# Expert rows of a PEER layer: one gather of u and v together, or two gathers, with u two tiles ahead

### What does this kernel compute?

```python
eidx = ...   # (tokens, 8 heads, 16 picks), rows of 16384 experts
gate = jax.nn.softmax(sc, axis=-1)

def chunk(args):
    xc, ec, gc = args
    act = jnp.einsum('cd,chkd->chk', xc, expert_u[ec])
    w = gc * jax.nn.gelu(act)
    return jnp.einsum('chk,chkd->cd', w, expert_v[ec])
```

### Which lines change?

The host passes `expert_u` and `expert_v` as two tensors, and each has 8 slots of its own, in the same memory as before. Each tile is gathered by two indirect DMAs of 128 rows of 4 KB. GpSimd issues u of tile n+2 and then v of tile n. A u slot is gathered into again after VectorE's dot product of its tile, a v slot after TensorE's addition. The last tile is like the others, and its own indices are gone. All arithmetic stays as it is.

```diff
-        raw = at("raw", 0, [P, NB, 2, D])
+        raw_u = at("raw_u", 0, [P, NB, D])
+        raw_v = at("raw_v", 32, [P, NB, D])
...
-            for n in range(SLOTS):
+            def gather_u(n):
                 p, k = divmod(n, TOPK)
                 if k == 0:
                     pool.wait_ge(s_eidx, p + 1)
                 if n >= NB:
 
+                    pool.wait_ge(s_dot, n - NB + 1)
+                index = bass.IndirectOffsetOnAxis(ap=eidx[:, p, k:k + 1], axis=0)
+                nc.gpsimd.indirect_dma_start(raw_u[:, n % NB, :], None, expert_u, index).then_inc(s_got_u[n % NB], 16)
+
+            def gather_v(n):
+                p, k = divmod(n, TOPK)
+                if n >= NB:
+
                     pool.wait_ge(s_y, n - NB + 1)
-                if n < SLOTS - 1:
-                    index = bass.IndirectOffsetOnAxis(ap=eidx[:, p, k:k + 1], axis=0)
-                    nc.gpsimd.indirect_dma_start(raw[:, n % NB].rearrange("p a d -> p (a d)"), None, expert_uv, index
-                                                 ).then_inc(s_got[n % NB], 16)
-                    continue
...
+                index = bass.IndirectOffsetOnAxis(ap=eidx[:, p, k:k + 1], axis=0)
+                nc.gpsimd.indirect_dma_start(raw_v[:, n % NB, :], None, expert_v, index).then_inc(s_got_v[n % NB], 16)
+
+            for n in range(AHEAD):
+                gather_u(n)
+            for n in range(SLOTS):
+                if n + AHEAD < SLOTS:
+                    gather_u(n + AHEAD)
+                gather_v(n)
...
-                dve.wait_ge(s_got[n % NB], 16 * (n // NB + 1))
-                v.scalar_tensor_tensor(raw[:, n % NB, 0, :], raw[:, n % NB, 0, :], 1.0,
+                dve.wait_ge(s_got_u[n % NB], 16 * (n // NB + 1))
+                v.scalar_tensor_tensor(raw_u[:, n % NB, :], raw_u[:, n % NB, :], 1.0,
...
-                pe.wait_ge(*((s_last_v, 16) if n == SLOTS - 1 else (s_got[n % NB], 16 * (n // NB + 1))))
+                pe.wait_ge(s_got_v[n % NB], 16 * (n // NB + 1))
```

More of the change, by code:

```diff
@@ L77 @@
 NB = 8
+AHEAD = 2
 LATE_ADA = (6, 9, 12, 15)
@@ L85, in build @@
           k_upT, v_up, w_group, pool_scale, keys, pool_band, rope_k, rope_q, ident_in, token_in, place_in, iota_in, fold_in,
-          expert_uv, out):
+          expert_u, expert_v, out):
     base = (nc.sbuf_base + 31) // 32 * 32
@@ L178, in build @@
         eidx = at("eidx", 75, [P, RPAIRS, TOPK], U32)
-        last_idx = at("last_idx", 75.5, [P, 2], U32)
         junk = at("junk", 76, [P, HALF])
@@ L280, in build @@
         s_gate = sem("gates_ready")
-        s_last_v = sem("last_v_gathered")
-        s_got = [sem(f"expert_gathered{i}") for i in range(NB)]
+        s_got_u = [sem(f"expert_u_gathered{i}") for i in range(NB)]
+        s_got_v = [sem(f"expert_v_gathered{i}") for i in range(NB)]
         s_dot = sem("expert_dot")
@@ L359, in _ @@
                 if n >= NB:
-                    pool.wait_ge(s_y, n - NB + 1)
-                if n < SLOTS - 1:
-                    index = bass.IndirectOffsetOnAxis(ap=eidx[:, p, k:k + 1], axis=0)
-                    nc.gpsimd.indirect_dma_start(raw[:, n % NB].rearrange("p a d -> p (a d)"), None, expert_uv, index
-                                                 ).then_inc(s_got[n % NB], 16)
-                    continue
[L368 to L372, removed]
+                    pool.wait_ge(s_dot, n - NB + 1)
[4 more added lines that the diff above has]
+                if n >= NB:
+                    pool.wait_ge(s_y, n - NB + 1)
+                index = bass.IndirectOffsetOnAxis(ap=eidx[:, p, k:k + 1], axis=0)
[6 more added lines that the diff above has]
+                gather_v(n)
         @block.scalar
@@ L755, in route @@
                                        ).then_inc(s_eidx, 1)
[L756 to L761, removed]
             def gates(p):
@@ L1027, in expert @@
                 pe.wait_ge(s_wd, n + 1)
-                pe.wait_ge(*((s_last_v, 16) if n == SLOTS - 1 else (s_got[n % NB], 16 * (n // NB + 1))))
+                pe.wait_ge(s_got_v[n % NB], 16 * (n // NB + 1))
                 for e in range(2):
-                    last = matmul(bank[0][tiles[e], :], wd[:, n % NWD, :], raw[:, n % NB, 1, halves[e]],
+                    last = matmul(bank[0][tiles[e], :], wd[:, n % NWD, :], raw_v[:, n % NB, halves[e]],
                                   n == 0, n == SLOTS - 1)
@@ L1108 @@
         "fold": np.tile(np.eye(TOK, dtype=f), (2, 2)),
-        "expert_uv": np.concatenate([a["expert_u"][0], a["expert_v"][0]], -1),
+        "expert_u": a["expert_u"][0], "expert_v": a["expert_v"][0],
     }
@@ L1131 @@
              "lat_w", "q_up", "k_upT", "v_up", "w_group", "pool_scale", "keys", "pool_band", "rope_k", "rope_q",
-             "ident", "token", "place", "iota", "fold", "expert_uv")
+             "ident", "token", "place", "iota", "fold", "expert_u", "expert_v")
     nc = bacc.Bacc("TRN2", target_bir_lowering=False, num_devices=1)
```

### What does the profiler show before the change?

The page is one execution under the profiler, slowest core; times in us unless marked ns, Lnnn a source line. Parts: engine busy times, 40 slices in busy tenths (PEclk is TensorE's granted clock), DMA queues, the critical chain, the costliest instruction groups (busy, mean ns, idle before and its releaser), DMA issues.

```text
span 399.3 us, 3107 instructions; the slowest of 8 cores (392.3 to 399.3 us)
## 1 busy us (share of the span) xinstructions
PE 261.5 (65%) x972; PEld 107.1 (27%) x972; DVE 218.3 (55%) x463; ACT 104.8 (26%) x290; POOL 81.1 (20%) x81
## 2 busy tenths in 40 slices
PE   2229969969999975788242755837565185666664
PEld 2229869435424321344000100101100020100011
DVE  0956331685729279243179966894346943344334
ACT  3040120200311221133214322253321443222324
POOL 5000001000000000004231633425323154322200
PEclk9999756969657999599655855567555576555556
DMA  7999989999993999999999999999999999999991
GB/s 185 324 335 341 314 227 328 337 351 346 339 349 121 361 310 332 349 341 348 340 346 344 332 312 346 345 341 346 335 346 338 336 307 345 343 341 341 346 359 74
DMA packets 20012, 127.76 MB, mean 320 GB/s; under 512 B 3078, under 2 KB 3926, under 8 KB 5018
## 3 DMA queue, kind: packets, MB, share of 16 engines
q0 software_dynamic: 9360, 67.11, 49.0%
q1 hardware_dynamic: 10344, 60.30, 45.4%
q10 hardware_dynamic: 292, 0.16, 0.1%
HBM read 127.30 MB, written 0.26 MB: 319 GB/s over the span
## 4 chain that ended last, share of the span: by engine, by line
DMA 42%; PE 31%; DVE 16%; ACT 4%; issue 3%; SPq 1%; POOL 1%; DVEq 0%; POOLq 0%
DMA raw<-in_expert_uv,eidx 32%; PE bank L802 24%; PE bank L853 7%; DMA latw<-in_lat_w 6%; DMA ring<-in_wstream 5%; DVE raw L779 4%; DVE mod L544 3%; POOL raw L364 1%; ACT wd L509 1%; SPq L320 1%; ACT wg L505 1%; ACT L487 1%; DVE cand L747 1%; DVE cand L750 1%; PE bank L975 1%
## 5 line engine op out<-in xcount | busy, mean ns | idle before, releaser
L802 PE MATMUL bank<-raw,wd 128*64 128x512 f32 x256 | 112.2, 992 | 88.1 <-ACT wd L509 87.8
L779 DVE SCALAR_TENSOR_TENSOR raw<-raw,xn2d 128x1024 f32<-128x1024 f32 x64 | 77.7, 1224 | 88.1 <-DMA raw<-in_expert_uv,eidx 87.9
L364 POOL DMA_INDIRECT raw<-in_expert_uv,eidx x63 | 71.6, 1136 | 236.5 <-DVE eidx L754 121.2
L544 DVE SCALAR_TENSOR_TENSOR mod<-ring,csm,mod 128x512 f32<-128x512 f32 x96 | 72.1, 751 | 21.4 <-DMA ring<-in_wstream 18.7
L802 PEld LDWEIGHTS bank<-raw,wd 128*64 128x64 f32 x256 | 19.9, 197 | 179.5 <-ACT wd L509 168.8
L501 ACT ACTIVATE gel<-actv 128x1 f32<-128x1 f32 x64 | 12.9, 201 | 134.5 <-DVE raw L779 134.5
L802 PE MATMUL bank<-ring,xw 128*64 128x512 f32 (+1 forms) x80 | 25.3, 694 | 0.7 <-DMA ring<-in_wstream 0.7
L509 ACT ACTIVATE wd<-fold,wg 128x64 f32<-128x64 f32 x64 | 22.2, 348 | 2.1
L505 ACT ACTIVATE wg<-gate,gel 128x1 f32<-128x1 f32 x64 | 18.8, 294 | 2.1
L802 PE MATMUL bank<-ones,mod 128*128 128x1 f32 x32 | 7.4, 354 | 15.1 <-DVE mod L544 15.1
L853 PE MATMUL bank<-latw,xa 128*128 128x160 f32 x64 | 14.2, 383 | 2.7 <-DMA latw<-in_lat_w 2.7
(11 more groups left out here) (178 smaller groups left out, 248.0 us busy)
## 6 DMA issues: line engine op xcount, KB each, us to landing
ring<-in_wstream SPq DMA_DIRECT2D x50, 1024.0 KB, 17.5
xa<-in_xa SPq DMA_DIRECT2D x2, 1024.0 KB, 25.5
latw<-in_lat_w SPq DMA_DIRECT2D x2, 832.0 KB, 28.7
wq<-in_q_up SPq DMA_DIRECT2D x1, 1024.0 KB
key_sb<-in_keys SPq DMA_DIRECT2D x1, 1024.0 KB, 13.9
raw<-in_expert_uv,eidx POOLq DMA_INDIRECT x63, 19.7
xw<-in_xw SPq DMA_DIRECT2D x1, 320.0 KB, 4.7
wkT<-in_k_upT SPq DMA_DIRECT2D x1, 256.0 KB
```

The source lines that it names most:

```text
L364: nc.gpsimd.indirect_dma_start(raw[:, n % NB].rearrange("p a d -> p (a d)"), None, expert_uv, index).then_inc(s_got[n % NB], 16)
L544: last = v.scalar_tensor_tensor(m, ring[:, ring_slot("A", i), k, :], csm[:, 1, 4 * kh + k:4 * kh + k + 1], m, ALU.mult, ALU.add)
L779: v.scalar_tensor_tensor(raw[:, n % NB, 0, :], raw[:, n % NB, 0, :], 1.0, xn2d[:].rearrange("p e n -> p (e n)"), ALU.mult, ALU.mult, accum ...
L802: return nc.tensor.matmul(o, l, r, start=bool(first), stop=bool(last))
```

### How long did it take before?

| | |
|---|---|
| time, median of 3 runs (401.7, 408.15 and 402.6 us) | 402.6 us |
| profiled execution, span of its slowest core (core 6) | 399.3 us |
| spans of the 8 cores in it | 392.3 to 399.3 us |
| busy share PE / DVE / ACT / POOL | 65% / 55% / 26% / 20% |
| DMA, whole span | 127.76 MB, mean 320 GB/s |
| of it the gathers (queue 0) | 67.11 MB in 9360 packets |
| first gather issued, last gather issued | 183.6 us, 373.7 us |

### Did it help?

The edit cost 2.7% of the run time.

The changed kernel takes 411.7 us (median of 4 runs, 409.8 to 415.9) and the kernel before, on the same chip, 402.2 us (median of 4, 400.3 to 408.2). The ratio is 1.0272 with a 95% interval of 1.0167 to 1.0377: slower, by 9.6 us; the interval leaves out 1, but not a loss of under 2%. The prediction was 400 us, in a range of 393 to 408 us. In some executions the cores of one die ran over 1% longer at a lower clock, or the whole kernel over 1.5% longer than at its quickest, and ratios leave such executions out, as readings of a profile leave out such a die.

What follows compares the result with a forecast made beforehand. The prediction took the stage to be bound by DMA, with the same 67 MB to move. It took 2 us at the end and up to 1 us of better filled queue off 402.6 us, for about 400 us, range 393 to 408 us.

Steps and rivals of the forecast that it cites:

- the DMA bounds the stage: From the first gather at 183.6 us to the end: DMA engines busy for 0.99 mid-stage, at 342 GB/s.
- 4 KB rows by themselves don't hold the engines below 342 GB/s: Gathers: the last tile, already fetched as 4 KB rows, lands at 406 GB/s, share 0.98.
- the sum: Whole kernel: 2 us at the end and up to 1 us of better filled queue, 402.6 - 2.5, about 400 us.
- the lead of u saves 2 us at the end: End of the stage: last weights ready when the last v lands, only one tile's matmul left; 2 us less.
- a better filled queue wins up to 1 us: Gather queue mid-stage: fuller queue recovers part of the missing one per cent of busy share; up to 1 us.
- The way to the other side: GpSimd: two issues slowed towards 1.98 us outlast a tile's 3.07 us, about 414 us; 0.15 for slower by over 2%.

### Why was the prediction wrong?

The main cause of the measured 9.6 us is the size of the gathered rows: the change fetches every 8 KB row as two rows of 4 KB, and the stage is bound by its DMA engines, busy for 0.99 of the time with either. They spend 203.8 us on the gathers' packets in place of 196.2 us, 7.6 us more for the same bytes. With the order and the one table of before put back and only the two 4 KB gathers a tile left, that time was 203.3 us, and the kernel still took 407.5 us against 400.0 us (ratio 1.0177, 1.0098 to 1.0255). Smaller rows also mean twice the issues on GpSimd. With 8 KB rows and a second, tiny gather behind each, the engines' time grew by 2.5 us, 1.1 us of it the added packets, and the kernel took 404.3 and 405.6 us, where the kernel before took 400.5 to 406.1 us. So the second issue may account for a part of the 7.6 us, but not for most of it.

- **That the DMA bounds the stage** was right: share 0.99 before and after, and GpSimd, VectorE and TensorE waited.
- **That 4 KB rows by themselves don't hold the engines below 342 GB/s** is the step that failed. With them the engines brought 322 to 330 GB/s from 190 to 375 us, at a busy share of 0.98 to 1.00, where before it was 338 and 339. The step was read from 406 GB/s on core 6 of the kernel before, from 387 to 389 us, while the last tile's 4 KB rows landed. Two things were unlike the middle of the stage. The window held 45 packets of 8 KB beside 108 of 4 KB, so only a little over half of its bytes were 4 KB rows. And other cores had finished reading. The windows of the kernel before, on core 0 and on core 7:

```profile
385.00:390.00 5.00, 3.68 (x9) 0.72 (x9) 0.79 (x2) 3.46 (x9) 0.00 (x0) 0.50 0.01 5
...
385.00:390.00 5.00, 3.83 (x8) 0.59 (x8) 1.27 (x4) 3.17 (x8) 0.00 (x0) 0.50 0.13 52
```

  Core 0 moved 5 GB/s there and core 7 52 GB/s, 8 GB/s from 387 to 389 us. Which core counts shows a little earlier: from 380 to 383 us core 5 had fallen to 128 GB/s, core 4 read at 374 GB/s, and the other six still read at 299 to 328 (each core's time from its own start). So a rate of mostly 4 KB rows with the neighbouring core done was set beside one of 8 KB rows with all cores reading. The like-for-like figures were in the packets, and the first pair stood in the trace of the kernel before: in the median 309 ns for 8 KB and, in the last tile, 159 ns for 4 KB, so two small ones take 9 ns more. On average, in the middle of the stage, it is 382 ns before against 2 x 199 in the changed kernel. An engine fetches 512 rows of 8 KB: 9 ns each are 4.6 us, some 7 ns more under load 3.6 us. (The mean of all cores is a little lower, which gives the 7.6 us.) The Trainium skill, page HBM Reference, section Specifications (TRN2), says that the two cores of a domain share its bandwidth, and that a core streaming alone runs well above its share; the trace agrees, with 342 GB/s in the middle and 406 at the end. The Trainium skill, page DMA: Bandwidth & Descriptors, section Why small descriptors are slow (HBM only), puts a fixed cost on every packet; the trace agrees in kind, with its 9 ns.
- **Left out of the sum: what u and v lying apart costs, and the drift of the engines with it.** The 16 parts of one gather landed 1.8 to 5.2 us apart before and 10.7 to 16.4 us after, and the run-out from 64 MB to the last row grew from 10.7 to 14.6 us. At some 3.2 us a tile (an estimate, 1 MB at 327 GB/s) such a spread is three to five tiles, which the slowest engines still had to fetch when the others were done. The drift comes when u and v of an expert are no longer fetched as neighbours. With both in step, neighbours against two tables was 407.5 against 414.7 us on one chip, and the spread 3.9 to 6.0 against 8.9 to 13.0 us. All u rows ahead of all v rows in one tensor drifted as well (413.2 us); so did neighbours with u fetched two tiles earlier (9.7 to 12.3 us). Distance in memory also costs in the steady part, the time from 10 MB to 64 MB: 166.2 us in the change, 167.0 us with its order undone and 168.0 us with all u rows ahead of all v rows, against 164.3 us with neighbours and 159.9 us before. So, by one profiled execution of each, 4.4 of the change's 6.3 us there came with the smaller rows and their second issue, and 1.9 with the two tables.
- **That the lead of u saves 2 us at the end** was right: from the last landing to the end it is 6.4 us after and 8.4 us before. The gain is there, and lies behind a landing that comes 11 us later.
- **That a better filled queue wins up to 1 us** was wrong: the share stayed at 0.99 and the rate fell.
- **The way to the other side** that was named, GpSimd's issues growing to 1.98 us and outlasting a tile, came out near in time (414 us) by luck, as its cause was wrong: the median issue is 0.94 us as before, and GpSimd had 8 of 25 us to spare.

What stays open is why neighbours keep the engines together. The runs show that they drift with distance in memory alone, and also with distance in time, where u slots came free earlier as well; which engines lag can't be read from the records. How the loss divides is also known only to a per cent or so: 1.8% for the small rows with their second issue, 1.2 to 1.8% for the distance, and 0.3 to 0.9% given back by the lead, as differences of ratios of which some come from different chips.

### What carries over to other kernels?

Where a stage is bound by gathers with the DMA engines busy throughout, the size of a row is part of the bound: splitting rows to reach one half earlier must win more than the second row costs every engine (here about 15 ns for each 8 KB, some 7 us in all), and here there were only 2 us to win, at the end. Read a rate from a stretch in which the other cores do what they do in the stage; the last microseconds aren't one. And a busy share of 0.99 says that the engines are occupied, not that they bring the same bytes: look at the rate and at the time of a packet beside it.

### What did the runs show of the hardware that was not expected?

- The 16 engines of one core can drift apart: the completions of one gather came 10.7 to 16.4 us apart in the changed kernel and 1.8 to 5.2 us before, and the kernel waits for the last of the 16. The time that this costs shows at the end, where the share fades (0.93, 0.44, 0.16) in place of dropping.
- Two gathers of 64 rows of 8 KB, into the lower and the upper 64 partitions, ran at 225 GB/s with the engines busy all the time, against 342 GB/s for one gather of 128 rows; the kernel took 495.4 us. The Trainium skill, page DMA: Bandwidth & Descriptors, section Rules for kernel authors, advises one transfer over 128 partitions in place of two over the halves, since both run on the same engines; the trace agrees with the advice, and the measured loss is a third of the rate. Its cause was not tried.
